# A two-layer decoder trunk on eight cores: who casts the weights, who sums the norms, and idle products on TensorE

### What is the reference?

```python
def rmsnorm(x, g):
    return x * rsqrt(mean(x * x, -1) + 1e-6) * g

def trunk(x, states):
    h = rmsnorm(x, ev_norm_g); p = h @ ev_w_in            # 1024 -> 2816
    yA = pool_mixer(p[:, :256])                            # causal window means, 4 x 64 channels
    yB = rwkv7_mixer(p[:, 256:])                           # 12 heads x 64, a state of 64 x 64 a head:
    #   S = S*w - (S kk)(kk a)^T + v k^T ; o = S r          # token by token
    x = x + concat(yA, yB) @ ev_w_out
    x = x + relu(rmsnorm(x, ff_g0) @ ff_w1[0])**2 @ ff_w2[0]       # 1024 -> 4096 -> 1024
    q = rmsnorm(x, od_norm_g) @ od_w_in                    # 1024 -> 2048
    yC = gmlp_mixer(q[:, :1024]); yD = rglru_mixer(q[:, 1024:])    # spatial gate; conv + linear recurrence
    x = x + concat(yC, yD) @ od_w_out
    x = x + relu(rmsnorm(x, ff_g1) @ ff_w1[1])**2 @ ff_w2[1]
    return rmsnorm(x, final_g), new states
```

### Which lines change?

It does five things.

- **Weights.** POOL's fifteen casts at the start are gone. SP loads the eleven `ev_w_in` units as fp32 (1 MB each) into four staging tiles, ACT and DVE cast them by turns straight into WB for the first chunk, and SP stores each bf16 unit to HBM for the later chunks. The casts of the rest are thinned: four in the first slot, two per chunk after it (36 by the end of the even mixer), 44 in MLP 0, each tied to a step of the first or second phase. Before MLP 0 and before the odd mixer SP sends six units ahead of what it sent there before.
- **Norm sums.** In both MLPs and the final norm POOL squares the tiles and adds them up (`pool_norm`), during the first phase of the block before; PE does one product with ones per half (`pe_norm_sum`) instead of eight. The first phase now waits for each feature tile of hf rather than for the last. Block 0 of MLP 1 is summed by POOL in four of the odd rounds. In the odd mixer POOL adds the squares in three steps (`pool_on1`) and PE does one product instead of eight, placed after the second projection tile.
- **Idle products.** `pe_warm` multiplies the identity by itself into a bank that the next real product overwrites: 4 in each of the 16 sample state steps, 6 ahead of the norm sum of an odd round, 8 ahead of each half of `pe_ow` and `pe_omix`.
- **Order in the even mixer.** The banks of `u` are taken right after those of `x`, and `n3` comes after `q1`.
- **The end.** y is stored in two halves per token half, and the last token half has a buffer of its own.

The core of the diff:

```diff
+    WSTG = [sb("WSTG%d" % i, 2048, at=inv - 18432 + 8192 * i) for i in range(4)]
+    NST = 11
+    def sp_stage(Y, u):
+        if u >= 4:
+            Y.wait_ge(*at("wc_v" if u % 2 else "wc_a", u - 4))
+        Y.e.dma_start(out=WSTG[u % 4][:, :], in_=dr[nm][i]).then_inc(*dma("wst%d" % (u % 4), u))
+    def sp_stage_out(Y, u):
+        Y.wait_ge(*at("wc_v" if u % 2 else "wc_a", u))
+        Y.e.dma_start(out=wbf[nm][i], in_=WB[u % NWS][:, :]).then_inc(*dma("wsv%d" % (u % NWS), u))
+    def act_wc(A, u):
+        if u % 2 == 0:
+            wc_ready(A, u)
+            A.e.activation(out=WB[u % NWS][:, :], in_=WSTG[u % 4][:, :], func=AF.Copy).then_inc(*inc("wc_a", u))
+    def pe_warm(P, ps, k):
+        for _ in range(k):
+            P.e.matmul(ps[:, 0:128], identR[:, :], identR[:, :], start=True, stop=True)
+    def pe_u_banks(P, ch):
+        for b in range(2):
+            for f in banks.free():
+                P.wait_ge(*f)
+            banks.use(("U", ch.pos, b), (sig("u_v" if b else "u_a"), (ch.pos,)))
-        return [s for s in st + [("x", ch), ("ho", ch), ("u", ch), n[1], ("h", ch), n[2], ("q1", ch)] if s]
+        return [s for s in st + [("x", ch), ("ho", ch), ("u", ch), n[1], ("h", ch), ("q1", ch), n[2]] if s]
-        elif u == "slot":
-            pool_cast(G, 15 + 7 * ch.pos, 15 + 7 * ch.pos + 7)
+            if ch.pos:
+                pool_cast(G, 2 + 2 * ch.pos, 3 + 2 * ch.pos)
+    def pool_norm(G, nm, hs, k, ready):
+        for h, (t0, n) in enumerate(hs):
...
+            G.e.tensor_tensor(out=pt[:, 0:n], in0=x, in1=x, op=ALU.mult).then_inc(*inc("pq", key, k))
+            G.wait_ge(*at("pq", key, k))
+            G.e.tensor_tensor(out=pq[h][:, 0:n], in0=pq[h][:, 0:n], in1=pt[:, 0:n], op=ALU.add).then_inc(*inc("pqs", key, k))
+    def pe_norm_sum(P, nm, hs):
+        for h, (t0, n) in enumerate(hs):
...
+            P.wait_ge(*at("pqs", (nm, t0), 7))
+            P.e.matmul(ps[:, 0:n], ones[:, :], pq[h][:, 0:n], start=True, stop=True).then_inc(*inc("ssum", (nm, t0), 7))
-        P.wait_ge(*at("onsq", b))
-        for k in range(8):
-            x = P.e.matmul(ps[:, 0:n], ones[:, :], osq[:, k * n:(k + 1) * n], start=k == 0, stop=k == 7)
+        pe_warm(P, ps, 6)
+        P.wait_ge(*at("onad", b, 2))
+        P.e.matmul(ps[:, 0:n], ones[:, :], osq[:, 0:n], start=True, stop=True).then_inc(*inc("onss", b))
+    def pool_on1(G, B):
+        for i, k in enumerate((4, 2, 1)):
+            G.wait_ge(*(at("onad", b, i - 1) if i else at("onsq", b)))
+            G.e.tensor_tensor(out=osq[:, 0:k * n], in0=osq[:, 0:k * n], in1=osq[:, k * n:2 * k * n], op=ALU.add).then_inc(*inc("onad", b, i))
-                    P.wait_ge(*at("nrm", ("f%d" % l, t0), 7))
+                        P.wait_ge(*at("nrm", ("f%d" % l, t0), k))
+    def pool_ffn(G, l):
+        for i, hs in enumerate(FBS):
+            if i + 1 < len(FBS):
+                for k in range(8):
+                    pool_norm(G, "f%d" % l, FBS[i + 1], k, f1_ready if l else f0_ready)
+            if l and i:
+                for k in range(8):
+                    pool_norm(G, "y", FBS[i - 1], k, y_ready)
+            if l == 0:
+                for j in range(15):
+                    G.wait_ge(*(at("f1", 0, 4 * j, hs[1][0]) if j < 8 else at("f2", 0, j - 8, 1, hs[1][0])))
+                    pool_cast(G, POOL_CASTS + 15 * i + j, POOL_CASTS + 15 * i + j + 1)
+            if B and 3 <= B.b < 7:
+                for k in (2 * B.b - 6, 2 * B.b - 5):
+                    pool_norm(G, "f1", FBS[0], k, f1_ready)
+        sp_weights(Y, last_in - 12 * 9 + NWS)
```

More of the change, by code:

```diff
@@ L266, in _build @@
     sq = [sb("sq%d" % i, 384) for i in range(2)]
+    pq, pt = [sb("pq%d" % i, 384) for i in range(2)], sb("pt", 384)
     rs = sb("rs", 384)
@@ L333, in sp_weights @@
                 Y.wait_ge(*at(plan[u - NWS][2], *plan[u - NWS][3]))
-            Y.wait_ge(*at(cast_of[nm, i], "all"))
+            if u - NWS < NST:
+                Y.wait_ge(*at("wsv%d" % (u % NWS), u - NWS))
+            if nm == "ev_w_in":
+                first = [plan[v][1] for v in range(NST)].index(i)
+                Y.wait_ge(*at("wsv%d" % (first % NWS), first))
+            else:
+                Y.wait_ge(*at(cast_of[nm, i], "all"))
             Y.e.dma_start(out=WB[u % NWS][:, :], in_=wbf[nm][i]).then_inc(*dma("WB%d" % (u % NWS), u))
@@ L837, in dve_bc @@
             V.wait_ge(*at("O", p - 1))
+        else:
+            V.wait_ge(*at("wc_a", NST - 1))
         for e in range(2):
@@ L1091, in pe_u @@
         for b, h0, h1 in ((0, 0, 8), (1, 8, 12)):
-            for f in banks.free():
-                P.wait_ge(*f)
-            ps = banks.use(("U", p, b), (sig("u_v" if b else "u_a"), (p,)))
+            ps = banks.of("U", p, b)
             for h in range(h0, h1):
@@ L1386, in even_steps @@
     def even_steps():
-        st = steps_norm(order[0]) + steps_prep(order[0]) + steps_norm(order[1])
+        st = steps_norm(order[0]) + [("wc", u) for u in range(NWS)]
+        for x in steps_prep(order[0]):
+            st.append(x)
+            if x[0] == "ev" and x[2] < 3:
+                st += [("wc", u) for u in range(NWS + 2 * x[2], min(NWS + 2 * x[2] + 2, NST))]
+        st += steps_norm(order[1])
         for s, ch in enumerate(order):
@@ L1578, in act_norm, with norm_row, act_norm_rs @@
             A.e.activation(out=sq[k % 2][:, 0:n], in_=src(k), func=AF.Square).then_inc(*inc("sq", key, k))
+        act_norm_rs(A, key, n)
+    norm_order = [("f0", t0) for t0, _ in FHS] + [("f1", t0) for t0, _ in FHS] + [("y", t0) for t0, _ in FHS]
+    def norm_row(nm, hs, h):
+        i = pool_norms.index((nm, hs[h][0]))
+        return (nm, hs[h][0]), pool_norms[i - 2] if i >= 2 else None
+    pool_norms = [("f0", t0) for t0, _ in FHS[2:]] + [("f1", t0) for t0, _ in FHS] + [("y", t0) for t0, _ in FHS]
+    def pool_norm(G, nm, hs, k, ready):
+        for h, (t0, n) in enumerate(hs):
+            key, before = norm_row(nm, hs, h)
+            for s, kk in ready(k, t0, n):
+                G.wait_ge(*at(s, *kk))
+            x = xt(k, t0, n)
+            if k == 0:
+                if before:
+                    G.wait_ge(*at("ssum", before, 7))
+                G.e.tensor_tensor(out=pq[h][:, 0:n], in0=x, in1=x, op=ALU.mult).then_inc(*inc("pqs", key, 0))
+                continue
+            G.wait_ge(*(at("pqs", norm_row(nm, hs, 1)[0], k - 1) if h == 0 else at("pqs", norm_row(nm, hs, 0)[0], k)))
+            G.e.tensor_tensor(out=pt[:, 0:n], in0=x, in1=x, op=ALU.mult).then_inc(*inc("pq", key, k))
[3 more added lines that the diff above has]
+        for h, (t0, n) in enumerate(hs):
+            for w in banks.free():
+                P.wait_ge(*w)
+            ps = banks.use(("ssum", (nm, t0)), (sig("rsl"), ((nm, t0),)))
+            P.wait_ge(*at("pqs", (nm, t0), 7))
+            P.e.matmul(ps[:, 0:n], ones[:, :], pq[h][:, 0:n], start=True, stop=True).then_inc(*inc("ssum", (nm, t0), 7))
+    def act_norm_rs(A, key, n):
         A.wait_ge(*at("ssum", key, 7))
@@ L2099, in pe @@
                 pe_ow(P, B)
-            if L:
-                pe_on2(P, L)
-            if N:
-                for nm in ("xr", "gv", "gu", "gt"):
+            for nm in ("xr", "gv", "gu", "gt"):
+                if N:
                     pe_oi(P, N, nm)
+                if L and nm == "gv":
+                    pe_on2(P, L)
             if B:
@@ L2216, in pool @@
                 pool_ln2(G, N)
+            if B and 3 <= B.b < 7:
+                for k in (2 * B.b - 6, 2 * B.b - 5):
+                    pool_norm(G, "f1", FBS[0], k, f1_ready)
+        pool_ffn(G, 1)
+        for k in range(8):
+            pool_norm(G, "y", FBS[2], k, y_ready)
     def sp(e):
```

103 lines of the change are left out of this document (73 added, 30 removed).

### Where does the old version spend its time?

One profiled execution on the slowest core, in us unless ns is written; L12 is line 12 of the kernel. 1 busy time (PEld: TensorE's weight loads), 2 busy tenths in 40 slices (PEclk: granted clock), 3 DMA queues, 4 the chain that ended last, 5 costly groups with the idle time before them and its releaser, 6 DMA issues.

```text
span 3082.7 us, 59375 instructions; the slowest of 8 cores (2989.6 to 3082.7 us)
## 1 busy us (share of the span) xinstructions
PE 2587.5 (84%) x21608; PEld 2081.8 (68%) x21608; DVE 1358.5 (44%) x2372; ACT 1087.5 (35%) x2449; POOL 680.7 (22%) x659
## 2 busy tenths in 40 slices
...
GB/s 113 181 109 158 164 110 94 127 165 165 165 123 183 167 133 117 118 114 70 113 160 127 78 101 83 110 132 146 136 133 122 166 138 103 76 103 103 103 130 106
DMA packets 117416, 388.81 MB, mean 126 GB/s; under 512 B 13920, under 2 KB 38816, under 8 KB 115424
## 3 DMA queue, kind: packets, MB, share of 16 engines
...
q0 software_dynamic: 2912, 47.72, 11.3%
...
## 4 chain that ended last, share of the span: by engine, by line
PE 60%; DMA 9%; DVE 8%; issue 7%; ACT 6%; POOL 5%; SPq 3%; DVEq 0%; ACTq 0%; POOLq 0%
PE psb L1983 15%; PE psb L2005 15%; DMA WB<-bf_ev_w_in 9%; PE psb L450 4%; PE psb L904 3%; PE psb L1598 3%; PE psb L911 3%; SPq L2222 2%; PE psb L790 2%; PE psb L1337 2%; DVE XC L1830 2%; ACT Q L925 2%; PE psb L1642 1%; PE psb L605 1%; PE psb L1097 1%
## 5 line engine op out<-in xcount | busy, mean ns | idle before, releaser
L1983 PE MATMUL psb<-hf,WB 128*128 128x384 bf16 (+1 forms) x3072 | 464.4, 315 | 14.7 <-DMA WB<-bf_ff_w 8.8
L2005 PE MATMUL psb<-ac,WB 128*128 128x384 bf16 (+1 forms) x3072 | 459.9, 313 | 0.1
L1983 PEld LDWEIGHTS psb<-hf,WB 128*128 128x128 bf16 x3072 | 302.1, 98 | 177.0 <-issue 21.5
L2005 PEld LDWEIGHTS psb<-ac,WB 128*128 128x128 bf16 x3072 | 300.4, 98 | 159.7 <-issue 1.1
L2018 ACT ACTIVATE rl<-psb 128x384 f32<-128x384 f32 (+1 forms) x384 | 157.4, 461 | 650.8 <-PE psb L1983 650.8
L2031 DVE TENSOR_TENSOR ac<-rl 128x384 bf16<-128x384 f32 (+1 forms) x384 | 184.7, 522 | 287.6 <-ACT rl L2018 287.2
L450 PE MATMUL psb<-hb,WB 128*128 128x128 bf16 (+1 forms) x2992 | 203.4, 231 | 99.4 <-DMA WB<-bf_ev_w_in 95.6
L946 DVE TENSOR_TENSOR Q<-Q,psb 128x256 fp32r<-128x256 f32 (+1 forms) x432 | 174.6, 446 | 213.2 <-ACT Q L925 142.8
L450 PEld LDWEIGHTS psb<-hb,WB 128*128 128x128 bf16 x2992 | 185.9, 105 | 110.1 <-issue 109.1
L904 PE MATMUL psb<-Q,P 128*128 128x256 f32 (+1 forms) x1152 | 219.7, 314 | 30.9 <-DVE Q L946 29.5
L2040 DVE TENSOR_TENSOR xall<-xall,psb 128x384 f32<-128x384 f32 (+1 forms) x96 | 45.8, 518 | 388.8 <-PE psb L2005 388.8
...
## 6 DMA issues: line engine op xcount, KB each, us to landing
WB<-bf_ff_w SPq DMA_DIRECT2D x192, 512.0 KB, 3.2
WB<-bf_ev_w_in SPq DMA_DIRECT2D x187, 512.0 KB, 6.5
WB<-bf_od_w_in SPq DMA_DIRECT2D x72, 512.0 KB, 4.3
WB<-bf_ev_w_out SPq DMA_DIRECT2D x68, 512.0 KB, 10.5
bf_ff_w<-ff_w POOLq DMA_DIRECT2D x64, 512.0 KB, 17.1
WB<-bf_od_w_out SPq DMA_DIRECT2D x36, 512.0 KB, 5.0
xb<-xin SPq DMA_DIRECT2D x16, 512.0 KB, 3.5
xscr<-xb SPq DMA_DIRECT2D x16, 512.0 KB, 2.9
```

Source lines behind the costliest of these rows:

```text
L1983: x = P.e.matmul(p[:, 0:n], w[:, k * 256 + c % 2 * 128:k * 256 + c % 2 * 128 + 128], hft(k, t0, n), start=k == 0, stop=k == 7)
L2005: x = P.e.matmul(p[:, 0:n], w[:, k * 128:k * 128 + 128], act_of(c, t0, n), start=c == 0, stop=c == 31)
```

### How long did it take before?

| | |
|---|---|
| median of 3 runs | 3099.31 us (3090.18 to 3320.53) |
| the profiled execution | 3084.27 us |
| its span, slowest core (core 0) | 3082.7 us |
| spans of the eight cores | 2989.6 to 3082.7 us |
| PE busy, DVE, ACT, POOL | 2587.5, 1358.5, 1087.5, 680.7 us |
| even mixer, from the first turning to the last of a prompt chunk (core 0) | 138.1 to 1411.3 us |
| MLP 0 | 1621 to 2114 us |
| odd mixer | 2115 to 2509 us |
| MLP 1 and final norm | 2531 to 3083 us |

### What happened to the run time?

New time over old: 0.9493, so faster.

The changed kernel takes 2931.53 to 2934.51 us where the kernel before takes 3079.22 to 3099.31 on the same chip: ratio 0.9493, 95% interval 0.9443 to 0.9544. The range, 2765 to 2940 us, held the time near its upper end; the forecast was 84 us too low, and five of its terms are mis-sized or of the wrong sign.

The account below looks back on a forecast made before the run. PE, busy 84% of the span, was the engine to shorten, with no single limit throughout. The terms sum to -238.5 from 3084.3, so 2846; with 4 added for the median, 2850 us, range 2765 to 2940.

Parts of the forecast that it names:

- Part 5: Between MLP phases: one product with ones per half, POOL's squares and additions covered by the first phase; -89 us.
- Part 6: Odd mixer: PE's sum behind four projection units, +1.7 us in each of eight rounds, +1 for MLP 1's sums; +15 us.
- low stretches stay: Rival on the slots: the lower level comes from PE's own gaps, slots gain 0; 2940 us, chance 0.15.
- three signs of being wrong: Slots' clock stays below 0.9; PE waits for POOL's sums after a first phase; odd rounds get shorter.
- Part 1: Start: the turning of chunk 0 comes at 88 to 90 us instead of 138; -48 us.
- Part 2: Fifteen slots: border wait goes, later casts cost nothing, two more low stretches than the middle; 1180 against 1273, -94 us.
- no low stretch at all: Rival on the slots: the border gap of 2.4 us was their seed; -180 and not -94, 2764 us, chance 0.14.
- Parts 3 and 4: Sample steps +2 us, ends -8 and +8 (nothing hidden); start of MLP 0 -5.5 us, as six units go ahead.
- The rival that POOL doesn't finish: DVE doubles POOL's operations, block 1 of MLP 1 has 108 us in 83; 2907 us, chance 0.04.
- Part 7: Start of MLP 1: sums are ready before, root and scaling remain, about 10 us instead of 22; -12 us.
- Part 8: End: from the last addition about 16 us remain where there were 23; -7 us.
- part 9: 44 casts in MLP 0 cost nothing, as loads are six ahead; 0 us.

Follow-up runs that it names:

- e7: Changed kernel with n3 ahead of q1 and the banks of U taken as before, so the turning waits for cen again; 2892.5 us.
- e8: Changed kernel with all casts in the slots, five in each of chunks 1 to 15 and none in MLP 0; 2919.8 us.
- e9: e7 with seven casts in a row at the head of each of slots 1 to 11, no others until the odd mixer; 3050.3 us.
- e1: Changed kernel with accumulators of their own for POOL's squares of y; 2895.0 us.
- e5: Changed kernel, but POOL begins the sums of block 1 of either MLP only when DVE has scaled both halves of block 0; 2911.9 us.

### Why was the prediction right, and where it was not?

The direction and the range held, and the starting casts, the casts in the slots and the serial norms were rightly found to be costs. That the range held was partly luck. My own parts gave 2800 to 2900 us; the range went to 2940 for slots without any gain, and the slots gained 81 us, while 52 of the 84 us missing came from parts 5 and 6. The rival "low stretches stay" gave 2940 us, near the measured time, and low stretches did stay, but its sum was not the one that happened. And two of my three signs of being wrong came true: six of the eight cores have a mean clock below 0.9 over the fifteen slots (0.85 on the slowest), and PE waits for POOL's sums after a first phase. Step by step:

- **Part 1** holds, 94 us where I had 88 to 90. The fp32 load is near what I worked out (324 GB/s from 10 to 64 us, when the last unit is in). But ACT's cast of the last unit, 1.91 us, stands ahead of the gate that PE waits for (5.24 us), and the last projection starts at 71.4. I counted the cast for its own unit only.
- **Part 2**: the size is near (1192 for 1180) and the working is not. "36 for the border" came as a gain in each slot at the upper level and was lost again to the clock; the failing step is that low stretches were set as two more than the middle, independent of the border. Alone the border costs 16 us in the mean (e7). The gain is that of the casts, whose rule in my text was a price for each; five in groups of two and three cost nothing (e8), seven in a row cost all of it (e9). My rival "no low stretch at all", with the gap as their seed, had the sign wrong as well.
- **Parts 3 and 4** have the wrong sign together (+5.6). Sample steps: the end "nothing hidden" was near, 0.31 us a step, since 24 products take the same time with idle ones beside them. MLP 0: the step "six units go ahead now" named what was won, the 8.8 us of the earlier trace rows, and not what is late next: x's store behind six loads, and DVE's scaling beside POOL.
- **Part 5** is off by 29: "the cover is POOL, 54 us in 83" weighed the operations and not the buffers they write. The sums of y could not start (e1); the step that failed is that POOL's sums start with the phase that is to cover them. The rival that POOL doesn't finish gave nearly this time (+25 in this block), by a cause that is not there.
- **Part 6**: the mechanism was right, three sizes were off. In a full round the ring grew by 3.4 us and not 1.7: the sum ended 10.8 us behind `ohb`'s end where I had 8.6 to 10.4, as PE's first two units took 5.3 us and not 3.7; I took the middle of two ends where all the slowness fell on one. That is some 21 us for my 13.6. The norm sums "in the shadow of PE's work except in the first" cost some 10 for my 1, most of it in the last full round, where POOL's four tile pairs (2341.3 to 2349.8) stand ahead of `a2`. And 7 us I had not counted: the late constants behind six units put the first `ohb` 17.3 us behind MLP 0 instead of 10.4, which ate the earlier start of the first projection. 38 in all.
- **Part 7** gave 4.5 of 12: DVE's tiles took 1.1 us and not 0.54 (e5). **Part 8** and **part 9** hold.
